# Seven-product feed-forward input: the first product goes straight into the PSUM bank of its sum, and the ScalarE and VectorE queues are reordered

## The edit

Copy 0 (the product b = 0) is written by ScalarE into the PSUM bank of b = 5 and no longer into SBUF; b = 5 then starts without clearing its bank and sums on top of it. So the add add11 on VectorE, the small copy that freed the bank, and the memset that announced h are gone, and h is announced by the event that frees its bank. The silu is done in two halves: the second token half from SBUF, the first token half straight from PSUM. In ScalarE's queue the split of the previous chunk's h (high_h) moves from behind copy 0 to behind copy 2, and hi7 of block 6 moves into the chunk that uses it. VectorE's queue is reordered: the second multiplication of h and the low parts of blocks 5 and 6 come at the head of the next chunk.

```diff
             def copy_product(s, c, k, j):
...
                 if j == 0:
-                    act.wait_ge(h_ready, k - 1)
-                    act.wait_ge(t_sum, 4 * (k // 22) + 4)
+                    begin_y = s.g0 + 2 * c
+                    act.wait_ge(freed[begin_y % NGRP], begin_y // NGRP)
                 if j == 1:
                     act.wait_ge(hlo_ready, k - 1)
+                    act.wait_ge(t_sum, 4 * (k // 22) + 4)
+                if j == 2:
+                    h_done(act, k - 2)
-                dst, src = ((sil[:, 0], 0), (h[:, 1], 1), (sil[:, 1], 0))[j]
+                dst, src = ((ps(g - 1)[:, 0, 0:HT], 0), (h[:, 1], 1), (sil[:, 1], 0))[j]
...
             def silu_sums(s, c):
                 i = seven_index[s.chunks[c]]
-                act.wait_ge(pre_ready, 2 * i + 2)
+                g = s.g0 + 2 * c
                 sil = ff_buffers(s, c)[0]
-                nc.scalar.activation(sil[:], sil[:], ACT.Silu).then_inc(silu_ready, 1)
+                act.wait_ge(pre_ready, i + 1)
+                nc.scalar.activation(sil[:, 1], sil[:, 1], ACT.Silu).then_inc(silu_ready, 1)
                 settled(act, silu_ready)
+                wait_filled(act, g)
+                free(nc.scalar.activation(sil[:, 0], ps(g)[:, 0, 0:HT], ACT.Silu), g)
+                act.wait_ge(freed[g % NGRP], g // NGRP + 1)
...
                     for c in range(first, s.n):      # ScalarE's queue
                         copy_product(s, c, k, 0)
                         if c > 0:
-                            high_h(s, c - 1, k - 1)
+                            hi7(ch[c], 6)
                         if n is not None:
                             hi7(n, 0)
                         copy_product(s, c, k, 1)
                         if n is not None:
                             hi7(n, 1)
                         copy_product(s, c, k, 2)
+                        if c > 0:
+                            high_h(s, c - 1, k - 1)
                         if n is not None:
-                            for b in range(2, 5):
+                            for b in range(2, 6):
                                 hi7(n, b)
                         else:
                             hi(f0)
+                        if hf == 0:
+                            keep(2 * l, c - 3)
                         silu_sums(s, c)
-                        if n is not None:
-                            hi7(n, 5)
-                        if hf == 0 and 3 <= c < 3 + KD:
-                            keep(2 * l, c - 3)
-                        if n is not None:
-                            hi7(n, 6)
...
                     for c in range(first, s.n):      # VectorE's queue
+                        if c > 0:
+                            gated_second(s, c - 1)
+                            lo7(ch[c], 5)
+                            lo7(ch[c], 6)
                         if n is not None:
                             lo7(n, 0)
+                            lo7(n, 1)
+                        add12(s, c)
                         if c > 0:
                             low_h(s, c - 1, k - 1)
-                        if n is not None:
-                            lo7(n, 1)
-                            lo7(n, 2)
-                        add12(s, c)
                         add22(s, c)
                         if n is not None:
-                            lo7(n, 3)
-                            lo7(n, 4)
+                            lo7(n, 2)
                         else:
                             lo(f0)
-                        add11(s, c)
                         if n is not None:
-                            lo7(n, 5)
-                        gated_sums(s, c, k)
+                            lo7(n, 3)
+                        gated_first(s, c)
                         if n is not None:
-                            lo7(n, 6)
+                            lo7(n, 4)
+                    gated_second(s, s.n - 1)
                     low_h(s, s.n - 1, k0 + s.n - 1)
...
-                            ins = T.matmul(out, wt[:, k], x, start=(b in (0, 1, 5) and k == 0 and wt is wh and x is xh),
+                            ins = T.matmul(out, wt[:, k], x, start=(b in (0, 1) and k == 0 and wt is wh and x is xh),
```

More of the change, by code:

```diff
@@ L480, in trunk @@
         musq_ready = sem("mu_squared")
-        h_ready, hhi_ready, hlo_ready = sem("h_ready"), sem("hhi_ready"), sem("hlo_ready")
+        hhi_ready, hlo_ready = sem("hhi_ready"), sem("hlo_ready")
         evac = sem("proj_evacuated")
@@ L562, in gn_of, with h_done @@
             return gn[hf if r in (0, 2) else 0]
+        def h_done(eng, k):
+            s = st[f"fi{k // 22}{k // 11 % 2}"]
+            g = s.g0 + 2 * (k % 11) + 1
+            eng.wait_ge(freed[g % NGRP], g // NGRP + 1)
         def ff_buffers(s, c):
-            if s.name[3] == "0" and c < 2:
-                return silb0[c], hb0[c]
+            if s.name[3] == "0" and c < 3:
+                return silb0[c % 2], hb0[c % 2]
             return silb[c % 2], hb[c % 2]
@@ L1480, in high_h @@
             def high_h(s, c, k):
-                act.wait_ge(h_ready, k + 1)
+                h_done(act, k)
                 if k == 22:
@@ L1559, in ffn @@
                             hi7(ch[3], b)
+                        hi7(ch[3], 5)
                         silu_sums(s, 2)
-                        hi7(ch[3], 5)
-                        hi7(ch[3], 6)
                         first = 3
@@ L2517, in gated_h @@
                 dve.wait_ge(freed[(g - 1) % NGRP], (g - 1) // NGRP + 1)
-                v.tensor_tensor(h[:], pT(g), sil[:], ALU.mult).then_inc(h_ready, 1)
-                settled(dve, h_ready)
-                free(v.tensor_copy(sml[0:1, 4:5], ps(g)[0:1, 0, 0:1]), g)
+                free(v.tensor_tensor(h[:], pT(g), sil[:], ALU.mult), g)
                 dve.wait_ge(freed[g % NGRP], g // NGRP + 1)
@@ L2559, in add22, with gated_first, gated_second @@
                 settled(dve, u3_used)
[L2561 to L2573, removed]
+            def gated_first(s, c):
+                sil, h = ff_buffers(s, c)
+                dve.wait_ge(silu_ready, seven_index[s.chunks[c]] + 1)
+                link(v.tensor_tensor(h[:, 1], h[:, 1], sil[:, 1], ALU.mult))
+            def gated_second(s, c):
                 g = s.g0 + 2 * c + 1
                 sil, h = ff_buffers(s, c)
-                dve.wait_ge(silu_ready, i + 1)
-                link(v.tensor_tensor(h[:, 1], h[:, 1], sil[:, 1], ALU.mult))
                 wait_filled(dve, g)
+                dve.wait_ge(freed[(g - 1) % NGRP], (g - 1) // NGRP + 1)
                 free(v.tensor_tensor(h[:, 0], ps(g)[:, 0, 0:HT], sil[:, 0], ALU.mult), g)
                 dve.wait_ge(freed[g % NGRP], g // NGRP + 1)
-                v.memset(sml[:, 5:6], 0.0).then_inc(h_ready, 1)
-                settled(dve, h_ready)
             def ffn(l):
@@ L2613, in ffn @@
                         lo7(ch[3], 1)
[L2614 to L2618, removed]
+                        lo7(ch[3], 2)
+                        lo7(ch[3], 3)
+                        gated_first(s, 2)
+                        lo7(ch[3], 4)
                         first = 3
```

## The computation

```python
D_FF = -(-8 * D_MODEL // (3 * 256)) * 256      # 2816
def ffn(u, li):
    gate, up = jnp.split(u @ w_ffn_in[li], 2, axis=-1)
    return (jax.nn.silu(gate) * up) @ w_ffn_out[li]
```

## The kernel as it stood

| | |
|---|---|
| median of 3 runs | 1622.9 us |
| profiled execution | 1617.79 us, span 1615.8 us |
| TensorE matmul, busy | 1385.2 us (86%) |
| VectorE, busy | 1062.3 us (66%) |
| ScalarE, busy | 694.3 us (43%) |
| GpSimd, busy | 583.8 us (36%) |
| chain that ended last, by engine | VectorE 30%, TensorE 24%, ScalarE 10%, GpSimd 5% |

### Its profile

The page is one execution under the profiler, slowest core; times in us unless marked ns, Lnnn a source line. Parts: engine busy times, 40 slices in busy tenths (PEclk is TensorE's granted clock), DMA queues, the critical chain, the costliest instruction groups (busy, mean ns, idle before and its releaser), DMA issues.

```text
span 1615.8 us, 30605 instructions
## 1 busy us (share of the span) xinstructions
PE 1385.2 (86%) x11764; PEld 1307.5 (81%) x11764; DVE 1062.3 (66%) x1643; ACT 694.3 (43%) x1140; POOL 583.8 (36%) x477
## 2 busy tenths in 40 slices
PE   4999977998977789978889989879867899788897
PEld 4899966667976779977789889879857799777896
DVE  3532378655678875357775888895868753577746
ACT  1211333344325554145543367863345541355424
POOL 2000121211355551044425447435456510444244
PEclk8999999899988899999999999989979999999998
DMA  9622397568210223412224122214212224222211
GB/s 326 197 78 79 121 328 267 214 239 286 65 41 27 79 62 90 123 53 78 70 75 130 53 66 80 85 57 126 75 27 78 62 88 123 54 78 71 72 54 54
DMA packets 213509, 175.04 MB, mean 108 GB/s; under 512 B 9079, under 2 KB 183932, under 8 KB 213252
## 3 DMA queue, kind: packets, MB, share of 16 engines
q1 hardware_dynamic: 208448, 160.13, 32.0%
q0 software_dynamic: 4800, 13.23, 2.4%
q10 hardware_dynamic: 140, 0.09, 0.0%
HBM read 167.87 MB, written 5.63 MB: 107 GB/s over the span
## 4 chain that ended last, share of the span: by engine, by line
DVE 30%; PE 24%; ACT 10%; POOL 5%; issue 3%; DVEq 0%; ACTq 0%; POOLq 0%
PE ps L3144 14%; DVE wlo L2252 11%; ACT whi L1334 4%; POOL raw L959 4%; PE ps L3153 4%; PE ps L3173 3%; PE ps L3302 2%; DVE gn L2465 2%; ACT HH L1485 1%; ACT silb L1526 1%; DVE wlo L2244 1%; DVE tL L2541 1%; DVE xc L2702 1%; DVE hb L2577 1%; DVE UL L2472 1%
## 5 line engine op out<-in xcount | busy, mean ns | idle before, releaser
L3302 PE MATMUL ps<-UH,whi 128*128 128x260 f32 x640 | 190.0, 297 | 71.1 <-DVE hb L2558 37.7
L2252 DVE TENSOR_TENSOR wlo<-raw,whi 128x512 fp32r<-128x512 f32 x200 | 187.7, 938 | 94.6 <-ACT whi L1334 91.3
L1323 ACT ACTIVATE whi<-raw 128x1408 fp32r<-128x1408 f32 (+3 forms) x64 | 101.3, 1582 | 239.1 <-PE ps L3144 186.3
L3302 PEld LDWEIGHTS ps<-UH,whi 128*128 128x128 f32 x640 | 123.3, 193 | 84.9 <-issue 82.7
L3302 PE MATMUL ps<-tH,whi 128*128 128x260 f32 x480 | 143.3, 299 | 49.8 <-ACT silb L1518 23.8
L3302 PE MATMUL ps<-UL,whi 128*128 128x260 f32 x640 | 183.0, 286 | 0.0
L3302 PE MATMUL ps<-UH,wlo 128*128 128x260 f32 x640 | 182.7, 285 | 0.0
L1334 ACT ACTIVATE whi<-raw 128x512 fp32r<-128x512 f32 x200 | 126.3, 632 | 80.5 <-POOL raw L959 61.5
L2244 DVE TENSOR_TENSOR wlo<-raw,whi 128x1408 fp32r<-128x1408 f32 (+3 forms) x64 | 131.5, 2054 | 38.0 <-ACT whi L1323 37.3
L954 POOL TENSOR_TENSOR wsum<-raw 128x512 f32<-128x512 f32 x40 | 65.4, 1634 | 229.9 <-PE ps L3144 152.1
L3302 PE MATMUL ps<-tH,wlo 128*128 128x260 f32 x480 | 139.6, 291 | 0.0
(11 more groups left out here) (554 smaller groups left out, 3850.4 us busy)
## 6 DMA issues: line engine op xcount, KB each, us to landing
raw<-in_w_ada SPq DMA_DIRECT2D x96, 512.0 KB, 6.9
raw<-in_w_ffn_in SPq DMA_DIRECT2D x88, 512.0 KB, 5.1
raw<-in_w_in_even SPq DMA_DIRECT2D x24, 512.0 KB, 4.7
raw<-in_w_ffn_out SPq DMA_DIRECT2D x32, 384.0 KB, 4.0
raw<-in_w_ffn_out SPq DMA_DIRECT2D x32, 320.0 KB, 3.2
raw<-in_w_in_odd SPq DMA_DIRECT2D x20, 512.0 KB, 4.5
raw<-in_w_out_odd SPq DMA_DIRECT2D x16, 320.0 KB, 3.6
page<-in_cache_k POOLq DMA_DIRECT2D x16, 256.0 KB, 5.2
```

The source lines that it names most:

```text
L1323: ins = nc.scalar.activation(whi[w][:, 0:f], raw[c % NRAW][:, 0:f], ACT.Identity)
L2252: v.tensor_tensor(low, seven_source(c, b), high.bitcast(F32), ALU.subtract).then_inc(seven_lo, 1)
L3302: ins = T.matmul(out, wt[:, k], x, start=(b in (0, 1, 5) and k == 0 and wt is wh and x is xh), stop=(k == 3 and wt is wl_), skip_group_che ...
```

## Measured

The kernel now needs 3.9% less time.

The changed kernel takes 1559.1 us against 1622.6 us before: 63 us less, a ratio of 0.961 (95% interval 0.959 to 0.963). One of its four executions took 2340.5 us at a mean granted clock of 0.742 and does not enter the ratio; the other three, at 0.950 to 0.953, took 1558.7 to 1559.3 us. The profiled execution took 1558.73 us with a span of 1557.0 us, against 1617.79 us and 1615.8 us.

What follows compares the result with a forecast made beforehand. The prediction took the kernel to be bound by waits running in a ring between queues, no engine saturated. 38 chunks x (13.1 - 11.4) = 65 us, less a few us, gave 1563 us, between 1537 and 1592 us.

Steps and rivals of the forecast that it cites:

- TensorE stands still for copy 1 because ScalarE waits for h and splits it, and the change takes that away: Seven-product stages: TensorE waits 12.1 us in ten chunks for copy 1, behind ScalarE's wait for h; the change removes that wait.
- The adds move ahead of most low parts: VectorE's queue: add12 and add22 move ahead of most next-chunk low parts; TensorE's wait for add22 was 11.5 us in ten chunks.
- add11 and the freeing copy leave VectorE, 0.58 us a chunk, and that carries part of the gain: VectorE loses 0.43 + 0.15 = 0.58 us a chunk, going from 10.5 us busy to about 9.9 us.
- The chunk comes to 11.4 us because VectorE and TensorE, both just under 11 us, are nearly full: A chunk falls from 13.1 to some 11.4 us, with remaining misfits of two nearly full queues, VectorE and TensorE.
- the 65 us that were forecast at one rate: Gain over the 38 chunks counted in the loops: 38 x (13.1 - 11.4) = 65 us.
- A shorter chunk makes GpSimd's sums overlap more of VectorE's low parts: GpSimd's sums overlap more of VectorE's low parts in the shorter chunk; a few us are taken off the gain for it.
- The risk: Late block 5 delays the next through low parts 5 and 6: 0.5 us a chunk more, 1642 us; slower, chance 0.06.

## Afterwards

### Why the prediction was right, and which of its steps were not

The forecast was 1563 us (1537 to 1592); the kernel takes 1559.1 us. The main cause of the 63 us is the order of the work in two queues: ScalarE makes high part 0 of the next chunk and copies the partial products before it splits h of the previous chunk, and VectorE does add12 and add22 before low part 2 of the next chunk. With the split of h put back ahead of copy 1 the kernel took 1594.9 us, with the two adds put back behind low part 2 it took 1591.5 us, and with both queues in the old order it took 1603.6 us, though the seed was kept (the first product written into the PSUM bank in which b = 5 goes on summing, which makes add11 needless). With both new orders and the seed taken out it took 1562.5 us. The clock does not explain the 63 us: in the steady part of the first stage both kernels have a granted clock of 1.00, and in the second stage 0.99.

What the order acts on is the time of a turn, from one sum of GpSimd to the same sum one chunk later. It was 13.1 us in both stages and is 11.9 us in the first and 11.2 us in the second.

- *TensorE stands still for copy 1 because ScalarE waits for h and splits it, and the change takes that away.* The move is right and the wait, 12.1 us in ten chunks before, is no longer in the list of waits. But that wait was not what set the time of a chunk. The turn before leads from the second multiplication over the split of h to high part 0 of the next chunk and on to GpSimd's sum, and TensorE is not in it; in the new order high part 0 no longer stands behind the split. With the split back in front a chunk of the second stage takes 11.57 us in place of 11.21, and one of the first stage 13.2 us in place of 11.9, or 13.6 us where the granted clock falls (0.88). So the clock, which the forecast does not mention, adds 0.4 us to some chunks and is the smaller part of the loss.
- *The adds move ahead of most low parts.* Right, and as large as the other: 32 us are lost without it, some 7 of them in six chunks in which the granted clock fell.
- *add11 and the freeing copy leave VectorE, 0.58 us a chunk, and that carries part of the gain.* This step failed. With them put back in the new queues the time is 1562.5 us, 3 us above the kernel after, the intervals of the two ratios to before nearly coincide (0.959 to 0.964 and 0.959 to 0.963), and a turn of the second stage is 11.21 us in both: they fall into time in which VectorE waits for the silu. In the old queues the seed does bring time, 19 us and 0.52 us a turn, where add11 stood in the turn ahead of the silu.
- *The chunk comes to 11.4 us because VectorE and TensorE, both just under 11 us, are nearly full.* The sum held and its reason did not. With 16 chunks in the first stages and 22 in the second, 16 x (13.1 - 11.9) + 22 x (13.1 - 11.2) = 61 us, against the 65 us that were forecast at one rate. The forecast divided 104.9 us of VectorE by ten chunks; 136 us at 13.1 us hold 10.4, so it was 10.1 us a chunk and not 10.5. Now VectorE is busy 83% in the second stage, 100.28 us in 121 / 11.21 = 10.8 chunks, which is 9.3 us a chunk, and TensorE 111.51 us, 10.3 us a chunk. The limit is a ring over GpSimd's two sums, ScalarE's high parts and silu, VectorE's multiplications and low parts, and back to GpSimd. With low parts 4 and 5 put ahead of both multiplications VectorE does the same operations, a turn of the second stage took 10.89 us, and the kernel 1547.4 us, 12 us less. That the 11.4 us came out so near is luck in part: nothing in the forecast gives the length of this ring.
- *A shorter chunk makes GpSimd's sums overlap more of VectorE's low parts.* This failed for the low parts of the weights: over the run those of the sums went from 1118 to 851 ns and those of the raw blocks stayed at 938 and 944 ns, as the new order puts other work beside GpSimd. That work is longer now: in the second stage the low part of h went from 700 to 1162 ns and the first multiplication from 429 to 619 ns.
- *The risk: the low parts 5 and 6 stand behind the second multiplication, which waits for the silu of the bank of b = 5, so that a late block 5 delays the next one.* Low parts 5 and 6 do stand in the turn, behind the silu and both multiplications, and the place of the multiplications costs the 12 us named above. But block 5 is not late: in 121 us of the second stage the silu of its bank waited for TensorE once, 1.0 us.

Why it matters what stands beside GpSimd is seen in a turn of the kernel after. A 128x512 low part takes 0.69 us by itself. The low part of h (700 ns before) began at 753.08 us, while GpSimd's sum ran until 753.74 us, and took 1.22 us; low part 2 began at 754.79 us, while the next sum ran until 755.43 us, and took 1.19 us. Both end about 0.55 us after the sum does. By the Trainium skill, page "SBUF — State Buffer", section "SBUF: two separate sides", VectorE with two SBUF inputs and a GpSimd operation that reads SBUF share a port pair under an exclusive lock, and whichever starts second waits for the first to end. The trace agrees in kind: what is left after the sum is 0.55 us, somewhat less than the full 0.69 us, and add12 and add22 (752.62 and 754.33 us), which read one operand from PSUM, take 0.43 us beside the same two sums.

```profile
752.62 0.43 DVE L2558 TENSOR_TENSOR silb<-ps,silb 128x260 f32<-128x260 f32 x1
753.08 1.22 DVE L2534 TENSOR_TENSOR HL<-hb,HH 128x520 fp32r<-128x520 f32 x1
754.33 0.43 DVE L2566 TENSOR_TENSOR hb<-ps,hb 128x260 f32<-128x260 f32 x1
754.79 1.19 DVE L2262 TENSOR_TENSOR wlo<-raw,whi 128x512 fp32r<-128x512 f32 x1
```

### What to carry to other kernels

When no engine is full, follow one item of work from an operation to its next occurrence, with each start against the end before it, until the turn closes: that sum is the time of a chunk, and what stands in it is worth moving. An engine's wait beside the turn, like TensorE's for copy 1 here, can vanish without being what the time hung on. An operation that the turn does not hold is nearly free (add11: 0.58 us a chunk for about nothing), and one that it holds costs about its length (0.52 us a turn with the old queues), even if its engine idles elsewhere. Put what releases another engine (copies, adds that give back a bank) ahead of what this engine needs only later, and fill the wait for another engine's answer with work that does not depend on it.

### What was not expected of the hardware

With h split early, TensorE's clock fell to 1.2 GHz in part of the chunks of the first stage, behind a single wait of 1.74 us for example, and TensorE lost 1.6 us each time. The chunk lost 0.4 us (13.62 against 13.23 us), as the rest fell into later waits. With VectorE's queue of before the same fall made a chunk 13.4 us in place of 12.5 us. In these two runs, then, a fall of the clock cost a chunk only what the waits beside it did not take up.

The length of the last wait does not tell whether the clock falls. In the run with h split early the matmuls went on 0.12 us apart behind a wait of 1.63 us (at 550.65 us) and fell to 0.21 us apart behind 1.74 us; in the run with VectorE's queue of before they went on 0.12 us apart behind waits of 2.16 and 2.12 us (573.34 and 585.81 us) and fell behind 2.15 us (598.29 us). What decides it stays open. The kernel before waits twice a chunk, 1.15 and 1.28 us in a turn of its second stage, and shows a granted clock of 0.99 for 700 to 836 us.
